# The opening of a three-block transformer kernel: the first modulation's rows move ahead of the tokens

**Profiler page.** The page is one execution under the profiler, slowest core; times in us unless marked ns, Lnnn a source line. Parts: engine busy times, 40 slices in busy tenths (PEclk is TensorE's granted clock), DMA queues, the critical chain, the costliest instruction groups (busy, mean ns, idle before and its releaser), DMA issues. The chain is left out here.

```text
span 3668.6 us, 42188 instructions
## 1 busy us (share of the span) xinstructions
PE 3333.2 (91%) x17058; PEld 2636.7 (72%) x17058; DVE 1671.9 (46%) x2620; ACT 1162.1 (32%) x1873; POOL 975.9 (27%) x418
## 2 busy tenths in 40 slices
PE   4999989989999799999998875989999888889998
PEld 3887767867888588888787662368887664568887
DVE  5995566554331323355500997532211585631211
ACT  2232364224443322122332213333223224533222
POOL 0001322433444122322332110024443220024443
PEclk7999999998999799999999997889999888889999
DMA  4232324441223122334321000012232110013332
GB/s 178 92 98 91 130 95 154 154 166 64 98 95 95 61 86 93 126 133 139 112 75 58 18 18 6 1 62 95 97 110 88 52 46 26 1 58 98 96 94 86
DMA packets 91197, 315.98 MB, mean 86 GB/s; under 512 B 10742, under 2 KB 12534, under 8 KB 90234
## 3 DMA queue, kind: packets, MB, share of 16 engines
q1 hardware_dynamic: 88060, 303.69, 25.6%
q10 hardware_dynamic: 2944, 9.60, 0.7%
HBM read 311.16 MB, written 2.10 MB: 85 GB/s over the span
## 5 line engine op out<-in xcount | busy, mean ns | idle before, releaser
L245 POOL TENSOR_TENSOR terms<-streams,terms 128x1024 fp32r<-128x1024 f32 (+2 forms) x414 | 975.6, 2357 | 2670.8 <-ACT terms L233 2670.8
L454 PE MATMUL bank<-terms,terms 128*128 128x512 f32 (+2 forms) x3936 | 1477.4, 375 | 49.1 <-DVE terms L721 17.7
L455 PE MATMUL bank<-terms,terms 128*128 128x512 f32 (+2 forms) x3936 | 1468.9, 373 | 0.0
L456 PE MATMUL bank<-terms,terms 128*128 128x512 f32 (+2 forms) x3936 | 1467.1, 373 | 0.0
L233 ACT ACTIVATE terms<-streams 128x1024 fp32r<-128x1024 f32 (+1 forms) x462 | 475.5, 1030 | 1802.1 <-PE bank L456 1624.8
L454 PEld LDWEIGHTS bank<-terms,terms 128*128 128x128 f32 x3936 | 749.3, 190 | 200.8 <-issue 52.1
L456 PEld LDWEIGHTS bank<-terms,terms 128*128 128x128 f32 x3936 | 749.1, 190 | 129.2
L455 PEld LDWEIGHTS bank<-terms,terms 128*128 128x128 f32 x3936 | 750.9, 191 | 123.5
L1642 DVE TENSOR_TENSOR stage<-stage,bank 128x256 f32<-128x256 f32 (+1 forms) x88 | 54.6, 621 | 596.6 <-ACT stage L1632 596.6
L1085 DVE SCALAR_TENSOR_TENSOR arena<-arena,vec 128x512 f32<-128x512 f32 x240 | 162.5, 746 | 0.2
L1625 DVE TENSOR_TENSOR terms<-stage,terms 128x512 fp32r<-128x512 f32 (+1 forms) x66 | 116.5, 1769 | 0.0
(11 more groups left out here) (334 smaller groups left out, 3133.1 us busy)
## 6 DMA issues: line engine op xcount, KB each, us to landing
streams<-in_ffn_w SPq DMA_DIRECT2D x104, 512.0 KB, 3.5
streams<-in_w_mod SPq DMA_DIRECT2D x72, 512.0 KB, 3.5
streams<-in_w_up SPq DMA_DIRECT2D x44, 512.0 KB, 3.5
streams<-in_w_gu SPq DMA_DIRECT2D x44, 512.0 KB, 3.5
streams<-in_w_ada SPq DMA_DIRECT2D x32, 512.0 KB, 3.5
streams<-in_w_down SPq DMA_DIRECT2D x32, 512.0 KB, 3.6
streams<-in_w_v SPq DMA_DIRECT2D x24, 512.0 KB, 3.8
streams<-in_ffn_w SPq DMA_DIRECT2D x24, 384.0 KB, 3.3
```

Source lines behind the costliest of these rows:

```text
L245: gp.tensor_tensor(self.low(m), self.raw(n), self.high(m), ALU.subtract).then_inc(self.low_made.sem, 1)
L454: pe.matmul(out, high[:, at], x_high, start=kk == start, stop=False)
L455: pe.matmul(out, high[:, at], x_low, start=False, stop=False)
L456: mm = pe.matmul(out, low[:, at], x_high, start=False, stop=kk == kts - 1)
```

**Timings so far.**

| | before |
|---|---|
| time, median of 3 runs | 3661.3 us (3655.49 to 3663.13) |
| time of the profiled execution | 3671.62 us |
| its span | 3668.6 us |
| PE busy | 3333.2 us (91%) |
| DVE busy | 1671.9 us (46%) |
| ACT busy | 1162.1 us (32%) |
| POOL busy | 975.9 us (27%) |
| TensorE clock granted, mean | 0.943 |
| 0 to 24.5 us: PE busy, DMA share | 0.03 us, 0.76 then 1.00 and 1.03 |
| 35 to 50 us: PE busy, DVE busy, DMA share | 1.11 us, 15.00 us, 0.28 |

**Task.**

```python
def layer_norm(x, g=None, b=None):
    mu = jnp.mean(xf, axis=-1, keepdims=True)
    var = jnp.mean(jnp.square(xf - mu), axis=-1, keepdims=True)
    y = (xf - mu) * lax.rsqrt(var + LN_EPS)
...
mod = jnp.einsum("bd,de->be", jax.nn.silu(c), w_ada[l]) + b_ada[l]
shift1, scale1, gate1, shift2, scale2, gate2 = jnp.split(mod[:, None, :], N_MOD, axis=-1)
h = layer_norm(x) * (1.0 + scale1) + shift1
t = token_mixer(h, ...)          # begins with the dense product h @ w_in
```

**Modification.** ScalarE issues early loads 1 and 3 first and the tokens behind them. On VectorE the sixteen modulation instructions stand ahead of the centring.

```diff
     def scalar(self, act):
         k = self.k
-        act.dma_start(k.X, k.ap["x_t"].rearrange("(k p) t -> p k t", p=P)).then_inc(k.x_loaded.sem, 16)
         for g in (1, 3):
             self.early(act, g)
+        act.dma_start(k.X, k.ap["x_t"].rearrange("(k p) t -> p k t", p=P)).then_inc(k.x_loaded.sem, 16)
         act.wait_ge(*k.c_loaded(16))
...
     def vector(self, dve):
         k = self.k
-        self.centring(dve)
         dve.wait_ge(*k.c_made(0))
         c = k.arena[:, B1_C:B1_C + D]
         for t in range(EARLY):
...
             dve.scalar_tensor_tensor(w, w, 1.0, c, ALU.mult, ALU.mult, accum_out=k.mod1[:, t:t + 1]
                                      ).then_inc(k.mod_done.sem, 1)
+        self.centring(dve)
         dve.wait_ge(*k.loaded(0))
```

**Predicted.** The norm's chain behind the later tokens was to set the scaling's start: 35.5 + 14.5 + 3.1 = 53.1 us instead of 61.3, about 8 us gained, less half a microsecond for GpSimd, giving 3653.5 us (range 3645 to 3662).

**Effect.** New time over old: 0.9975, so close to no change.

| | before | after |
|---|---|---|
| time, median of 15 runs each | 3662.51 us (3655.49 to 3670.35) | 3652.79 us (3648.53 to 3659.08) |
| ratio, with 95% interval | | 0.9975 (0.9968 to 0.9983) |
| profiled execution: time, span | 3671.62 us, 3668.6 us | 3648.53 us, 3646.6 us |
| tokens there (first mean matmul) | 24.47 us | 35.45 us |
| modulation passes, first to end of last | 35.0 to 57.7 us | 19.0 to 37.4 us |

The changed kernel is faster: by the ratio, 9.2 us of 3662.51 (interval 6.2 to 11.7 us). The norm's scaling and the first dense matmul both start 7.57 us earlier.

The account below looks back on a forecast made before the run.

Parts of the forecast that it names:

- The price of the later tokens: Opening loads: tokens, now last on their queue, land at about 35.5 us, 11 us later than before.
- the strongest way to the other side: Opening: tokens land near 45 us, GpSimd also holds up the reciprocal, scaling starts about 64 us, kernel takes 3664 us.
- The norm behind the tokens: First norm: 14.5 us from tokens to root, at 50 us, then 3.1 us from reciprocal to scaling, at 53.1 us.
- The end of the passes: VectorE's opening: first early load there at 12.6 us, sixteen passes of 1.2 us each over near 30 us.
- The half microsecond for GpSimd: First norm: half a microsecond taken from the gain, as GpSimd's two low parts may hold up the reciprocal.
- The gain reaches the end whole: Behind the opening: one dependent sequence with loads issued on demand carries the whole gain, about 7.5 to 8 us, through.

**Why the prediction was right, and where a step of it was not.**

**The main cause.** The change makes the kernel faster because VectorE does the sixteen modulation passes (1.22 us each) while it would otherwise wait for data, so that the scaling of the first norm, ahead of which no dense matmul can start, begins at 53.73 us of the span instead of 61.30. That is 7.57 us. The first dense matmul starts at 56.60 us instead of 64.17. When a delay of 8.5 us was put in front of the reciprocal of the changed kernel, the time went back to 1.0008 (0.9998 to 1.0019) of the kernel before.

**The forecast** was 3653.5 us (3645 to 3662), a gain of some 7.5 to 8 us; the kernel took 3652.79 us, 9.2 us less by the ratio (6.2 to 11.7). The forecast of 7.5 to 8 lies inside that interval, and so does the 7.57 us of the traces. The medians of 15 runs each differ by 2.1 us more than 7.57, and against 29 further runs of the kernel before by only 0.7 us more. Nothing shows that this rest comes from the change: six kernels that differ only in the opening spread by 5.4 us behind it. Part of the close hit is luck. The scaling was forecast for 53.6 us and came at 53.73, but half a microsecond that the sum set aside for GpSimd was not needed, and another half, which it did not hold, came in the norm (both below).

**The price of the later tokens: held.** The prediction let the tokens take the place of the last early load, about 35.5 us. They were there at 35.45 us (before: 24.47), not near 45 us as in the strongest way to the other side. The step rested on the loads sharing a full DMA system, so that the same bytes end at the same time; in the changed kernel the DMA engines' share was 1.00 to 1.03 from 8 us until the tokens were there. With one 2 MB load left out they were there at 30.74 us.

**The norm behind the tokens: nearly held.** 14.5 us were counted from the tokens to the end of the root; it took 15.05 (35.45 to 50.50). From the reciprocal to the scaling 3.1 us were counted and 3.13 taken. The half microsecond came between the tokens and the centring (5.94 us instead of 5.40), in the eight small products that spread the mean over the partitions. Before, then after:

```profile
28.50 1.33 PE L622 MATMUL bank<-rstd,strip 128*128 128x128 f32 x8 [0.40 <-ACT rstd L674]
```
```profile
39.49 1.86 PE L622 MATMUL bank<-rstd,strip 128*128 128x128 f32 x8 [0.40 <-ACT rstd L674]
```

In the four kernels of the experiments these eight took 1.16 us, and the granted clock during them was 1.00 (full speed) in all six. Why they differ is not shown; the change does not touch them, and with the same order of the loads they took 1.86 us in one kernel and 1.16 in two others.

**The end of the passes: wrong, at no cost.** The prediction had the first early load there at 12.6 us, as before, and the passes over near 30 us. They began at 19.03 and ended at 37.4 us. With only the tokens put first on their queue again, the passes began at 12.68 us. So the landing of the first early load depends on what shares the DMA engines with it. These are the packets and bytes of the two queues between 8 and 16 us, before and then after (q1 is SyncE's queue with early loads 0 and 2, q10 is ScalarE's; count, MB, share of the DMA engines' time):

```profile
q1 hardware_dynamic: 198, 2.98, 87.5%
q10 hardware_dynamic: 195, 0.40, 12.8%
```
```profile
q1 hardware_dynamic: 128, 1.82, 53.2%
q10 hardware_dynamic: 114, 1.61, 46.9%
```

Before, the two queues moved as many packets as each other, but ScalarE's were rows of the tokens, 2 KB each, and SyncE's were mostly rows of 16 KB: seven times the bytes. After, both queues carried 16 KB rows and shared about evenly, so SyncE's first load was later. The Trainium skill, "DMA: Bandwidth & Descriptors", section "Queues, rings and completion order", says that each DMA engine takes the queues with work in turn, a packet at a time, and that such a packet holds several descriptors. What the profile counts as packets here are single rows. The counts of 198 and 195 agree with taking turns; how many rows go in one turn they do not show. The error did no harm because the passes had until 41.35 us, when the mean was spread: 4 us of slack were left of the 11 or so that were forecast.

**The half microsecond for GpSimd: not needed.** The prediction feared for the reciprocal, which now falls beside GpSimd's two low parts (47.95 to 52.60 us). It took 0.95 us, as before. The modulation passes had been held up: before, with GpSimd at work from 36.43 us, two took 3.35 us instead of 1.21, and with the tokens last and the passes behind the centring, two did again, from 48.45 us. One difference between the two instructions is that the reciprocal reads one tile in SBUF and the pass reads two; the reciprocal is also smaller (128 columns, not 1024), and no run varies one of these alone. The Trainium skill, "SBUF — State Buffer", section "Who interferes with whom", says that a VectorE instruction with two SBUF inputs contends with a GpSimd instruction that reads SBUF, and one with a single input outside the two-port modes does not; these durations agree. With no pass beside it, GpSimd was faster too: its pair took 4.65 us instead of 6.39.

**The gain reaches the end whole: held, as closely as the runs can tell.** Over six kernels whose scaling started between 48.31 and 72.49 us, the time less that start stayed between 3597.5 and 3602.9 us. A line through the six rises by 0.91 us per microsecond, with room for some 0.6 to 1.2.

**Each half by itself**, which the prediction did not price: the tokens last with the passes behind the centring made the kernel 11.7 us slower (7.3 to 16.1), the passes first with the tokens still first on the queue made it 5.9 us faster (2.6 to 9.5). By the traces the two shifts of the scaling are +11.19 and -4.61 us, and together -7.57: a later load pays only if the engine has other work for the time.

**What to carry to other kernels.**

Where an engine waits for one input at the opening and has work on another input behind it, order the loads and the engine's program together; here either alone gave less (5.9 us) or cost time (11.7 us). When all loads share a full DMA system, moving one load up moves another back by its bytes (here the tokens, from 24.47 to 35.45 us, by two loads of 2 MB), so ask which of the inputs has the longer chain of dependent work behind it, and which has only slack.

A gain of a few microseconds in a kernel of milliseconds is read from where the work behind it starts, and from the medians of many runs. Two single profiles of these kernels differed by 22.0 us where 7.57 were in the opening. Look at the granted clock of each run beside its time: the profiled execution of the kernel before had 0.943, that of the changed one 0.950.

**What the runs showed of the hardware that was not expected.**

- The bytes that a DMA queue got went with the size of its rows. Two queues at once moved 198 and 195 packets in 8 us, with 2.98 and 0.40 MB. The first 2 MB early load, issued at 1.19 us on SyncE's queue, let VectorE start at 12.68 us beside the tokens' 2 KB rows and at 19.03 us beside another load of 16 KB rows.
- A VectorE pass with two SBUF inputs and a GpSimd subtraction took turns in whole instructions here, by their times; neither was slowed throughout. The first two fences are from the kernel before (GpSimd, then VectorE), the third from the kernel with six more passes between the root and the reciprocal:

```profile
36.43 3.11 POOL L245 TENSOR_TENSOR terms<-streams,terms 128x1024 fp32r<-128x1024 f32 x1 [35.99 <-ACT terms L233]
39.50 3.32 POOL L245 TENSOR_TENSOR terms<-streams,terms 128x1024 fp32r<-128x1024 f32 x1
```
```profile
37.27 3.35 DVE L1040 SCALAR_TENSOR_TENSOR arena<-arena,streams 128x1024 f32<-128x1024 f32 x1
...
40.55 3.35 DVE L1040 SCALAR_TENSOR_TENSOR arena<-arena,streams 128x1024 f32<-128x1024 f32 x1
```
```profile
47.80 4.64 POOL L245 TENSOR_TENSOR terms<-streams,terms 128x1024 fp32r<-128x1024 f32 x2 [47.36 <-ACT terms L233]
50.45 3.07 DVE L1051 SCALAR_TENSOR_TENSOR arena<-arena,streams 128x1024 f32<-128x1024 f32 x1 [3.75 <-ACT rstd L694]
```

  Each of the three long passes ends 1.08 us behind the end of a GpSimd instruction (39.54, 42.82 and 52.44 us), whether it had started 2.3 or 2.0 us before that end. The GpSimd instructions that stood against passes took 3.11 and 3.32 us and each ended 2.20 us behind the end of a pass (37.34 and 40.62 us); those that met none took 2.35. In the kernel with six more passes only the first took 3.07 us; the others took 1.21 each.
